# The mLSTM head's denominator column leaves the numerator matmuls and gets matmuls of its own

## What was changed

The four token blocks' numerators now stand two to a bank (acc 1 and 2), 256 columns each. The denominators are ten matmuls of one column each, into four columns of MROW's bank, and the row n is put behind them in the same bank instead of in acc 1. Because of that, the wait for ScalarE's copy of the row n (c_copied) stands ahead of the next head's MROW matmul, where it stood ahead of the numerators. VectorE reads the denominators in place, without the four copies, and divides the numerators in two operations of 128x512 in place of four of 128x256.

```diff
-        SCORES, MROW, STATE = ps_a, ps_b, acc[0]
-        NUM = [acc[1], acc[2], MROW, SCORES]
-        n_row = NUM[0][0:1, 0:MD]
+        SCORES, MROW, STATE, NUM = ps_a, ps_b, acc[0], acc[1:3]
+        DEN = MROW
+        n_row = DEN[0:1, 8:8 + MD]
...
+            if h:
+                pe.wait_ge(c_copied, 2 * h)
             nc.tensor.matmul(MROW[:, :], hr[:, h * P:(h + 1) * P], g_M[:, 0:S], start=True, stop=True).then_inc(mb_done, 1)
...
-            if h:
-                pe.wait_ge(c_copied, 2 * h)
             for m in range(MT):
                 for i in range(m + 1):
-                    last = nc.tensor.matmul(NUM[m][:, 0:MD + 1], p_w[:, i, m * P:(m + 1) * P], v[:, i, 0:MD + 1],
+                    w = p_w[:, i, m * P:(m + 1) * P]
+                    nc.tensor.matmul(NUM[m // 2][:, m % 2 * MD:(m % 2 + 1) * MD], w, v[:, i, 0:MD], start=i == 0, stop=i == m)
+            for m in range(MT):
+                for i in range(m + 1):
+                    last = nc.tensor.matmul(DEN[:, m:m + 1], p_w[:, i, m * P:(m + 1) * P], v[:, i, MD:MD + 1],
                                             start=i == 0, stop=i == m)
             last.then_inc(num_ready, 1)
...
             dve.wait_ge(num_ready, h + 1)
-            for m in range(MT):
-                last = nc.vector.tensor_copy(top[:, m:m + 1], NUM[m][:, MD:MD + 1])
-            dlink(last)
-            dlink(nc.vector.tensor_scalar(neg, top, -1.0, None, ALU.mult))
-            dlink(nc.vector.tensor_tensor(out=top, in0=top, in1=neg, op=ALU.max))
+            dlink(nc.vector.tensor_scalar(neg, DEN[:, 0:MT], -1.0, None, ALU.mult))
+            dlink(nc.vector.tensor_tensor(out=top, in0=DEN[:, 0:MT], in1=neg, op=ALU.max))
...
-            for m in range(MT):
-                ins = nc.vector.tensor_scalar(h_o[:, m, :], NUM[m][:, 0:MD], inv[:, m:m + 1], None, ALU.mult)
+            for t in range(2):
+                ins = nc.vector.tensor_tensor(out=h_o[:, 2 * t:2 * t + 2, :],
+                                              in0=NUM[t][:, :].rearrange("p (m d) -> p m d", m=2),
+                                              in1=col(inv)[:, 2 * t:2 * t + 2, :], op=ALU.mult)
```

## What the kernel has to compute

```python
    s = jnp.einsum('bhtd,bhsd->bhts', q, k) * w_intra
    num = jnp.einsum('bhts,bhsd->bhtd', s, v) + a_inter[..., None] * jnp.einsum('bhed,bhtd->bhte', C, q)
    den = jnp.sum(s, axis=-1) + a_inter * jnp.einsum('bhd,bhtd->bht', n, q)
    h = num / jnp.maximum(jnp.abs(den), jnp.exp(-m_t))[..., None]
    ...
    C_new = a[..., None, None] * C + jnp.einsum('bhs,bhse,bhsd->bhed', w_s, v, k)
    n_new = a[..., None] * n + jnp.einsum('bhs,bhsd->bhd', w_s, k)
    ...
    h = (h - mu) * lax.rsqrt(var + LN_EPS) * head_norm.reshape(MLSTM_HEADS, MLSTM_DH).astype(F32)
```

## Baseline

| | |
|---|---|
| runs, us | 1702.65, 1703.62, 1718.85 |
| median, us | 1703.62 |
| the profiled execution, us | 1718.85 |
| its span, us | 1717.2 |
| TensorE busy | 1563.0 us, 91% |
| VectorE busy | 736.5 us, 43% |
| ScalarE busy | 542.9 us, 32% |
| granted TensorE clock 1350 to 1450 us (two windows) | 0.90, 0.88 |

### Its profile

The page is one execution under the profiler, slowest core; times in us unless marked ns, Lnnn a source line. Parts: engine busy times, 40 slices in busy tenths (PEclk is TensorE's granted clock), DMA queues, the critical chain, the costliest instruction groups (busy, mean ns, idle before and its releaser), DMA issues.

```text
span 1717.2 us, 20956 instructions
## 1 busy us (share of the span) xinstructions
PE 1563.0 (91%) x7694; PEld 1169.3 (68%) x7694; DVE 736.5 (43%) x1494; ACT 542.9 (32%) x859; POOL 678.8 (40%) x446
## 2 busy tenths in 40 slices
PE   6899999999999999999899999999555888799994
PEld 4677776577789777777667776677333555577773
DVE  6500010079800356685376557723027666410224
ACT  5522222312222243323333333333223443321221
POOL 2655542133333576575455455523201111133341
PEclk8999999999999999999999999999756889999997
DMA  6545541223333678676445555433841454822222
GB/s 211 171 117 145 154 130 50 65 74 114 105 94 100 209 226 266 186 224 194 170 131 168 161 178 151 147 98 112 297 111 45 154 175 133 300 83 77 86 86 104
DMA packets 137822, 249.08 MB, mean 145 GB/s; under 512 B 26526, under 2 KB 59410, under 8 KB 134446
## 3 DMA queue, kind: packets, MB, share of 16 engines
q10 hardware_dynamic: 66928, 122.86, 22.9%
q1 hardware_dynamic: 54162, 73.09, 13.2%
q0 software_dynamic: 16640, 51.92, 10.5%
HBM read 204.15 MB, written 43.66 MB: 144 GB/s over the span
## 4 chain that ended last, share of the span: by engine, by line
PE 77%; DVE 9%; DMA 4%; ACT 4%; issue 2%; POOL 1%; ACTq 1%; SPq 0%; DVEq 0%; POOLq 0%
PE acc L457 15%; PE acc L458 14%; PE acc L459 14%; PE acc L445 4%; PE acc L446 4%; PE acc L453 3%; PE acc L455 3%; PE acc L454 3%; PE ps_c L2275 2%; PE ps_a L1840 1%; PE acc L2249 1%; PE ps_a L1312 1%; POOL w_lo L408 1%; ACT z_tile L500 1%; PE ps_c L1393 1%
## 5 line engine op out<-in xcount | busy, mean ns | idle before, releaser
L408 POOL TENSOR_TENSOR w_lo<-w_raw,w_hi 128x1024 fp32r<-128x1024 f32 (+1 forms) x200 | 468.6, 2343 | 749.5 <-ACT w_hi L404 749.3
L457 PE MATMUL acc<-w_hi,x_hi 128*128 128x512 f32 (+1 forms) x1216 | 474.3, 390 | 3.6 <-POOL w_lo L408 1.9
L459 PE MATMUL acc<-w_hi,x_lo 128*128 128x512 f32 (+1 forms) x1216 | 464.5, 382 | 0.0
L458 PE MATMUL acc<-w_lo,x_hi 128*128 128x512 f32 (+1 forms) x1216 | 464.4, 382 | 0.0
L404 ACT CAST w_hi<-w_raw 128x1024 fp32r<-128x1024 f32 (+1 forms) x200 | 204.3, 1021 | 721.9 <-PE acc L446 678.6
L457 PEld LDWEIGHTS acc<-w_hi,x_hi 128*128 128x128 f32 x1216 | 229.6, 189 | 68.9 <-issue 19.3
L459 PEld LDWEIGHTS acc<-w_hi,x_lo 128*128 128x128 f32 x1216 | 229.2, 188 | 44.7
L458 PEld LDWEIGHTS acc<-w_lo,x_hi 128*128 128x128 f32 x1216 | 229.6, 189 | 41.7 <-issue 0.7
L445 PE MATMUL acc<-w_hi,x_hi 128*64 128x512 f32 (+1 forms) x368 | 141.5, 386 | 0.0
L446 PE MATMUL acc<-w_lo,x_hi 128*64 128x512 f32 (+1 forms) x368 | 141.0, 384 | 0.0
L453 PE MATMUL acc<-x_hi,w_hi 128*128 128x512 f32 x256 | 105.7, 413 | 0.0
(11 more groups left out here) (496 smaller groups left out, 1996.0 us busy)
## 6 DMA issues: line engine op xcount, KB each, us to landing
w_raw<-in_w_in ACTq DMA_DIRECT2D x136, 512.0 KB, 3.8
w_raw<-in_w_out ACTq DMA_DIRECT2D x32, 512.0 KB, 3.6
z_prompt<-z_tile ACTq DMA_DIRECT2D x52, 256.0 KB, 2.6
arena<-z_prompt SPq DMA_DIRECT2D x4, 2088.0 KB, 10.6
w_raw<-in_w_mem_kv ACTq DMA_DIRECT2D x16, 512.0 KB, 4.1
arena<-q_sample POOLq DMA_DIRECT2D x32, 256.0 KB, 4.2
w_raw<-in_w_in ACTq DMA_DIRECT2D x16, 300.0 KB, 3.0
x_in<-in_x_prompt SPq DMA_DIRECT2D x4, 1024.0 KB, 5.3
```

The source lines that it names most:

```text
L408: nc.gpsimd.tensor_tensor(out=w_lo[:, c % 2, :, 0:w], in0=w_raw[:, c % RAWS, :, 0:w], in1=w_hi[:, c % 2, :, 0:w].bitcast(F32), op=ALU.subt ...
L457: nc.tensor.matmul(acc[m][:, 0:w], xh, wh, start=first, stop=False)
L458: nc.tensor.matmul(acc[m][:, 0:w], xh, wl, start=False, stop=False)
L459: last = nc.tensor.matmul(acc[m][:, 0:w], xl, wh, start=False, stop=end)
```

## Measured

The edit cost 0.55% of the run time.

| | before | after |
|---|---|---|
| median, us | 1708.68 (6 runs, 1702.65 to 1718.85) | 1718.56 (6 runs, 1715.54 to 1721.43) |
| ratio after to before, 95% interval | | 1.0055 [1.0035, 1.0076] |
| profiled execution, us | 1718.85 | 1713.71 |

The change costs 0.55%, which is 9.4 us (0.0055 x 1708.68), with an interval of 6 to 13 us. All runs on record, on several chips, 48 of the kernel before and 24 of the changed one, have medians of 1707.7 and 1717.7 us, 10.1 us apart. The profiled execution of before was its slowest run and that of after was faster than all six timed runs, so the two spans must not be subtracted. A second profile of each is among the experiments.

The account below looks back on a forecast made before the run. No engine is full; the chain TensorE numerators, VectorE division, row n, ScalarE copies, TensorE scores bounds the heads. The terms 7.8 + 4.5 − 2.6 = +9.7 us on 1703.6 us gave 1713 us, range 1703 to 1722 us.

Parts of the forecast that it names:

- The one-column matmuls: Ten per head ahead of num_ready, 20 records more at 130 ns each: 2.6 us a head, +7.8 us in three heads.
- The one-column matmuls as hidden in the first head: First head: the added matmuls cost nothing, as TensorE was idle 4.77 us ahead of the row n, waiting for VectorE.
- The moved wait: MROW matmul waits for ScalarE's copy of row n: 0.5 us from first to second head, then 2.0 and 2.0; +4.5 us.
- VectorE's gain: Four denominator copies (0.36 us) and two division starts (0.3 us) removed: 0.65 us for each of four heads, −2.6 us.

## Looking back

### Why the prediction was right in its sum, and where its steps missed

The forecast was +9.7 us, within 1%, and +9.4 us [6, 13] was measured. The main cause of the loss is that two costs of similar size outweigh a smaller gain. The changed kernel without the ten one-column matmuls a head, or with only the wait (and the row n) put back where it stood, is at a ratio of 1.0016 to the kernel before, in place of 1.0055: each of the two is worth 6.7 us, uncertain by about 5 us. With neither of them (such a kernel leaves the denominators out) it is at 0.9970, a gain of 5.1 us [1.7, 8.7] that remains of the change. That the sum came out within 0.3 us is in part luck. The fall of the clock was left out, the wait was priced as if it overlapped nothing, and each step as measured is uncertain by 3 to 5 us, so the runs do not confirm the terms one by one.

In what follows a boundary is the time from the start of a head's numerators to the first scores of the next head; it rose from 15.0 to 18.3 us at the second and at the third boundary of the first two profiles.

**The one-column matmuls, forecast at 130 ns a record and 7.8 us in three heads.** The mechanism was right, the size too large and a part missing. In the changed kernel the 20 records of a head take 2.15 us from the first to the start of the state, 107 ns each. With 128 columns in place of one, the stretch took 2.39 us in place of 2.29 us by the timeline: the weight load is what is paid. The forecast was drawn from four key transposes in 0.66 us, 165 ns each with 128 columns; in groups of 20 such a record took 112 ns. The Trainium skill, page "TensorE: Matmul & The Clock Gate", section "LDWEIGHTS (loading the stationary operand)", puts a load at its number of columns over 1.2 GHz, which by estimate is 107 ns for 128 columns. The spacing of this case's records agrees; the load records themselves last 192 ns each and overlap. Own time in three heads is thus 6.4 us. The step left out the granted clock: behind this stretch it fell to one half (1.2 GHz) for 3.4 us, and the state's matmuls took 5.39 us in place of 3.62 us. That happened in 7 of the 9 times that a head after the first was profiled with the one-column matmuls in one block. It happened in none of 15 without them, in none of 3 with them spread between 256-column matmuls, and in none of 3 with 128 columns. Removing the clock fall alone shortened a boundary by 0.7 us of the 1.8, as VectorE's chain then ends last, and by nothing that the timed runs resolve (1.0062 [1.0037, 1.0086]). With the wait put back the same fall cost 1.4 us of a boundary (17.84 against 16.45 us).

**The one-column matmuls as hidden in the first head.** This was right in kind: TensorE still ends ahead of VectorE there. The idle time ahead of the row n was 4.77 and 3.33 us in the two profiles of before and 0.20 and 1.68 us in those of after. The added work went into that idle time.

**The moved wait, forecast at 0.5, 2.0 and 2.0 us.** It was right for the wait alone and wrong in its place. Alone in the kernel before it gave 2.9 and 2.6 us at the last two boundaries, with TensorE idle for 2.50 us in each, and +4.1 us in time [1.2, 6.8], against the 4.5 forecast. (The row of the scaled keys starts at 1365.38 us, not at the 1365.48 us that the forecast read; nothing hangs on the difference.) In the changed kernel TensorE's run of numerators, denominators, state and row n ends later, while VectorE and ScalarE still do their part, and the prediction added two delays that overlap. There the MROW matmul waited for ScalarE 1.14 us at the first boundary, 0.45 us where the clock had fallen and 1.14 us where it had not. Compared with the kernel in which the wait stands in its old place, that is a direct cost of 0.5 or 1.2 us a boundary, 2.2 to 3.6 us in all. The first boundary had been put at 0.5 us and costs 1.2 us. The timed runs give the wait 6.7 us (about 2 to 11). Whether that is more than the direct cost they do not settle. A cost beyond it may lie in the granted clock in the scores that follow: with the wait, the loop from the scores to the numerators took 26.2 to 26.4 us in 11 of 12 cases in the third and fourth head and 23.8 us once. Without it, 4 of 8 took 23.8 to 24.5 us. The instructions are the same, and the short ones have 3.4 or 6.8 us at half clock in place of 10.2 us or more. In the second head the counts show no such thing: of the loops under 27 us, two have the wait and one has not. That the longer pause at the boundary makes the long stretch likelier is argued from these counts, not shown.

**VectorE's gain, forecast at 2.6 us.** With both costs taken out, the kernel gains 5.1 us [1.7, 8.7], and the forecast lies in that interval. VectorE's own chain, from its first operation on the denominators to the first pass over the normalised output, was 0.64 and 0.62 us shorter in the second and third head (8.01 to 7.37 us in the second), as forecast (0.65), and 0.19 us in the last. The boundary gained more, 1.1 us (15.03 to 13.91). What was not counted is where the chain meets GpSimd's work (below). Before, the operation of four columns ahead of the hand-over to ScalarE took 1.98 us. In the kernel with both costs out it took 0.34 us, and an operation behind the hand-over took 1.94 us in its place, so ScalarE was released 2.4 us earlier in the chain.

**The range and the clock.** The forecast of 1713 us stood on a median of 1703.6 us before, which over six runs became 1708.7 us. That is why 1718.6 us after is 5.6 us above the forecast, still within its 1703 to 1722 us, while the difference of the two kernels came out as summed. One profile of each kernel would have misled by 6.5 us: the first pair differs by 2.9 us in the stage of the heads, the second by 11.7 us, the timed runs by 9.4 us.

### What to carry to other kernels

- A matmul of one column costs its weight load, here 107 ns a record and 2.15 us for ten f32 matmuls. The same column as the 257th of the numerator matmuls cost next to nothing: ten of them took 4.34 us with it and 4.31 us without. Take a column out of a matmul only if what it frees is worth more than a load for each set of weights.
- When two changes delay the same hand-over, price them together and each alone: their direct costs overlapped in the trace (0.5 or 1.2 us for the wait in place of 2.6). Four kernels, with both, one, the other and neither, showed that both costs are real and that a gain was hidden under them; with 6 to 10 runs of each, a cost of 6.7 us was known to within about 5 us only.
- Where the granted clock moves within the stage, compare two profiles of each kernel before believing a difference of a few us.

### What the hardware did that was not expected

**A block of one-column matmuls can lose the clock though the engine is not idle.** TensorE was at full clock and busy for 2.10 of 2.10 us in it, and the clock fell to one half in the next matmuls in 7 of 9 heads; with 128 columns in the same records it fell in none of 3. The Trainium skill's page "TensorE: Matmul & The Clock Gate", section "Part 1: The HAM clock gate (the "warmup" mystery)", says that the hardware gates the clock by how busy TensorE has been and that the moment shifts from run to run. The second half agrees: the changed kernel's second head fell in one profile and not in the other. For the first, the busy time of the records does not tell the two forms apart: it was full in both.

**VectorE waits for GpSimd in tiny operations.** The rows are start us, us, engine, line and operation. The changed kernel's timeline, second head, VectorE and GpSimd, and then the same stretch of the kernel before:

```profile
1346.88 2.35 POOL L1876 TENSOR_TENSOR between<-between 128x1024 f32<-128x1024 f32 x1 [46.54 <-ACT between L1983]
...
1347.26 0.16 DVE L1910 TENSOR_TENSOR between<-ps_b,between 128x4 f32<-128x4 f32 x1
1347.45 1.79 DVE L1911 TENSOR_TENSOR between<-between,keep_m 128x4 f32<-128x4 f32 x1
```

```profile
1362.14 2.35 POOL L1875 TENSOR_TENSOR between<-between,arena 128x1024 f32<-128x1024 f32 x1
1362.53 1.98 DVE L1924 TENSOR_SCALAR between<-between 128x4 f32<-128x4 f32 x1
```

An operation on four columns takes 1.79 us and ends at 1349.24, where GpSimd's ends (1349.23); the one before it, with one input in PSUM, took 0.16 us beside the same GpSimd operation. Before, it was another operation, 1.98 us, ending at 1364.51 with GpSimd's second (1364.49). In both kernels one operation of this head's chain is caught. The Trainium skill's page "SBUF — State Buffer", section "SBUF: two separate sides", says that VectorE and GpSimd share a pair of ports as an exclusive lock, which VectorE needs for operations with two SBUF inputs or in a 2-port mode. The trace agrees for the operation with two SBUF inputs, with 1.6 us of waiting; the one of before has a single input and waited 1.8 us, and no row shows in which mode it ran. What the change moved is which operation meets the lock.
